# Two pieces of an output projection's weights are split inside the attention loop ahead of it

## What was changed

The third and the fourth piece of `oa0` are cast in units 5 and 7 of the sparse attention's loop and cut in units 6 and 8, and no longer after it. ScalarE does the cast between the exponentials of its unit and its copy of the transposed probabilities (line 1945); VectorE does the cut behind its own copy (line 1426).

```diff
 # vector_program, attention(a, out_dst), in the loop over u
                     if a == 0 and 4 <= u <= 7:
                         cut(first_piece("out0") + u - 4, first_piece("out0") + u - 3)
+                    if a == 1 and u in (6, 8):
+                        cut(first_piece("oa0") + u // 2 - 1, first_piece("oa0") + u // 2)
 # vector_program
-            mixed("oa", 3, first_piece("oa0"), 2)
+            mixed("oa", 3, first_piece("oa0"), 4)
 # scalar_program, attention(a, out_dst), in the loop over u
                     if a == 0 and 3 <= u <= 6:
                         cast(first_piece("out0") + u - 3, first_piece("out0") + u - 2)
+                    if a == 1 and u in (5, 7):
+                        cast(first_piece("oa0") + u // 2, first_piece("oa0") + u // 2 + 1)
 # scalar_program
             attention(1, 0)
             p0 = first_piece("oa0")
-            cast(p0 + 2, p0 + 8)
+            cast(p0 + 4, p0 + 8)
```

## The computation

```python
def second_block(x, mem, ...):
    for i in range(DEPTH_2):
        proj = x @ nsa_w_in[j]                                   # i == 0
        mix = nsa_mixer(proj[..., :-XA_WIDTH], ...)              # sparse attention, 12 heads
        xa = memory_cross_attention(xq, mk, mv).reshape(B, S, XA_WIDTH)      # 4 heads
        y = jnp.concatenate([mix, xa], -1) @ w_out[i]            # the output projection
        x = layer_norm(DEEPNORM_ALPHA * x + y, ln_g[i, 0], ln_b[i, 0])
        f = hier_moe(x, moe_w_grp[i], ..., moe_w_gate[i], moe_w_up[i], moe_w_down[i])
        x = layer_norm(DEEPNORM_ALPHA * x + f, ln_g[i, 1], ln_b[i, 1])
...
def hier_moe(x, ...):
    # top-1 of 4 groups, top-2 of its 4 experts: gate is 0 for all other experts
    hdn = silu(einsum('sd,edf->sef', xs, w_gate)) * einsum('sd,edf->sef', xs, w_up)
    return einsum('sef,efd->sd', hdn * gate[..., None], w_down)
```

## The kernel as it stood

| | before |
|---|---|
| median of three runs | 1193.88 us |
| the profiled execution's own time | 1190.37 us |
| its span in the profile | 1188.6 us |
| TensorE matmul, busy | 1073.5 us (90%) |
| VectorE, busy | 446.1 us (38%) |
| ScalarE, busy | 356.4 us (30%) |
| chain that ended last: TensorE / VectorE / DMA / ScalarE | 77% / 9% / 5% / 4% |
| attention of this layer (460 to 507 us), TensorE busy | 41.24 of 47.00 us |
| the same, ScalarE / VectorE busy | 34.46 / 30.87 us |
| the same, DMA | 2 GB/s |

### Profiler output for the unedited kernel

How to read it: one execution, slowest core, us unless ns; L and a number is a source line. 1 busy time by engine, 2 the same in 40 slices (tenths; PEclk the granted TensorE clock), 3 DMA queues, 4 the chain that set the end, 5 groups by cost and what they waited for, 6 DMA issues and landing times.

```text
span 1188.6 us, 15423 instructions
## 1 busy us (share of the span) xinstructions
PE 1073.5 (90%) x6103; PEld 719.0 (60%) x6103; DVE 446.1 (38%) x951; ACT 356.4 (30%) x706; POOL 122.7 (10%) x155
## 2 busy tenths in 40 slices
PE   5999999999998998987999999857898799999983
PEld 5967899998867786674444443325566444444431
DVE  4644556665466545663100000045555310000004
ACT  4454355554354545721100000014461110000000
POOL 0621011110001002411000000010141100000001
PEclk9999999999999998998999999977889899999997
DMA  9744665554445360097999999953409599999991
GB/s 338 184 142 146 220 192 189 166 213 161 171 167 172 109 214 4 2 330 266 396 393 393 393 392 393 400 203 116 147 18 333 206 395 394 393 393 392 393 400 62
DMA packets 148193, 296.96 MB, mean 250 GB/s; under 512 B 10974, under 2 KB 40846, under 8 KB 148110
## 3 DMA queue, kind: packets, MB, share of 16 engines
q1 hardware_dynamic: 146526, 290.08, 67.5%
q0 software_dynamic: 1584, 5.77, 1.2%
HBM read 294.58 MB, written 1.25 MB: 249 GB/s over the span
## 4 chain that ended last, share of the span: by engine, by line
PE 77%; DVE 9%; DMA 5%; ACT 4%; issue 2%; POOL 1%; PEldq 1%; POOLq 0%; DVEq 0%; SPq 0%; PEld 0%; ACTq 0%
PE ps L776 33%; PE ps L1114 17%; PE ps L1130 7%; PE ps L1099 5%; PE ps L1143 4%; DMA arena<-in_moe_w_up 2%; DMA w<-in_moe_w_up 2%; PE ps L878 2%; PE ps L847 2%; PE ps L857 1%; PE ps L770 1%; ACT ring L1932 1%; PE ps L1254 1%; ACT gain L1932 1%; PE ps L996 1%
## 5 line engine op out<-in xcount | busy, mean ns | idle before, releaser
L1318 DVE TENSOR_TENSOR plo<-w,phi 128x1024 fp32r<-128x1024 f32 (+1 forms) x143 | 174.8, 1235 | 166.9 <-ACT phi L1903 166.4
L1903 ACT CAST phi<-w 128x1024 fp32r<-128x1024 f32 (+1 forms) x143 | 145.0, 1029 | 178.4 <-PE ps L776 165.7
L1114 PE MATMUL ps<-w,arena 128*64 128x512 f32 x640 | 156.7, 594 | 10.8 <-DMA w<-in_moe_w_up 7.4
L776 PE MATMUL ps<-hTr,phi 128*128 128x256 f32 x448 | 129.0, 288 | 4.5 <-DVE yTr L1308 4.5
L776 PE MATMUL ps<-yTr,phi 128*128 128x256 f32 x448 | 128.7, 287 | 0.0
L776 PE MATMUL ps<-hTr,plo 128*128 128x256 f32 x448 | 128.6, 287 | 0.0
L776 PE MATMUL ps<-phi,hTr 128*128 128x512 f32 (+2 forms) x272 | 105.1, 386 | 6.3 <-DVE yTr L1308 6.3
L1114 PEld LDWEIGHTS ps<-w,arena 128*64 128x64 f32 x640 | 49.5, 137 | 99.6 <-issue 99.3
L776 PE MATMUL ps<-phi,yTr 128*128 128x512 f32 (+2 forms) x272 | 104.5, 384 | 3.4 <-issue 1.9
L1778 DVE COPY yT<-ps 128x512 f32<-128x512 f32 x16 | 11.1, 692 | 254.3 <-PE ps L1130 254.3
L1114 PE MATMUL ps<-arena 128*64 128x512 f32 x384 | 100.0, 594 | 0.0
(11 more groups left out here) (287 smaller groups left out, 1453.1 us busy)
## 6 DMA issues: line engine op xcount, KB each, us to landing
w<-in_moe_w_down SPq DMA_DIRECT2D x48, 1024.0 KB, 14.2
w<-in_moe_w_gate SPq DMA_DIRECT2D x40, 1024.0 KB, 14.3
w<-in_moe_w_up SPq DMA_DIRECT2D x40, 1024.0 KB, 16.3
arena<-in_moe_w_up SPq DMA_DIRECT2D x24, 1024.0 KB, 14.6
arena<-in_moe_w_gate SPq DMA_DIRECT2D x24, 1024.0 KB, 14.2
w<-in_w_up SPq DMA_DIRECT2D x22, 1024.0 KB, 7.7
arena<-in_moe_w_down SPq DMA_DIRECT2D x16, 1024.0 KB, 15.2
w<-in_w_out SPq DMA_DIRECT2D x6, 2048.0 KB, 8.1
```

What stands on the lines that cost most here:

```text
L776: ins_ = e.matmul(o, l[a], r[b], start=first and i == 0, stop=last and i == 2, skip_group_check=group)
L1114: ins_ = e.matmul(bank[64 * ee:64 * ee + 64, :], xgs[p % 2][:, o:o + 64], half_view(kind, p, ee, ab)[:, c, :], start=(k == 0), stop=(k == 7))
L1318: e.tensor_tensor(plo[:, 0:m], slots[u % 3][:, j * m:j * m + m], phi[:, 0:m].bitcast(F32), ALU.subtract).then_inc(s_cut)
L1903: e.copy(pieces[p % 4][0][:, 0:m], slots[u % 3][:, j * m:j * m + m]).then_inc(s_cast)
```

## Forecast, written ahead of the run

The prediction took the tight attention loop to bound the change, the possible gains lying off the path: 0 gained, 2.0 to 2.8 us lost, some perhaps absorbed, so 1.5 us more, 1195.4 us; 1188 to 1199 us in 8 cases of 10.

## Timing with the edit

Change in run time: +0.70%.

The change makes the kernel slower: a median of 1201.94 us over 15 runs beside 1194.85 us for the kernel before over 15 runs. The ratio is 1.0070 with a 95% interval of 1.0052 to 1.0089, that is 8.4 us (6.2 to 10.6 us); the medians themselves are 7.1 us apart.

A forecast was written before the change was run, and what follows sets the result against it.

The forecast's parts named there:

- The sign: Whole kernel: slower than before, 1.5 us on the median; slower by over 1% had chance 0.04, within 1% 0.93.
- a cut of 1.18 us fits there but for 0.4 us, so 0.8 us for two: Attention loop: VectorE idles 0.75 us ahead of the next unit's mask, so two cuts cost 0.8 us without slack.
- about 1.0 us in each of two units: Attention loop: each cast right ahead of ScalarE's copy, for which TensorE already waits 0.34 us, costs this; 2.0 us in all.
- Some may be absorbed, so I put 1.5 us: Attention loop: part of the 2.0 to 2.8 us lost may be absorbed, leaving 1.5 us on the median.
- the sum: Whole kernel: 0 gained, 2.0 to 2.8 us lost by casts and cuts in the attention loop.
- both counts: Projection start: removing 4.4 us of hidden work gains nothing; expert weights' ring: filling some 5 us sooner only lengthens DMA idleness.
- the strongest way to the other side: Experts' stage: earlier fill, 2 MB fewer there, gives back about 5 us, for 1189 us; faster by over 1% 0.03.

## Looking back

### Why the prediction was wrong

The prediction was 1195.4 us, 1.5 us above the kernel before; the change measured 8.4 us above it by the ratio, 1201.94 us in the median. The sign was right and the size was not.

**The step that failed: "a cut of 1.18 us fits there but for 0.4 us, so 0.8 us for two".** The cut was put at the length that it has after the loop, with no multiply on GpSimd, into an idle time of VectorE that is 0.75 us long. But in that very time GpSimd runs its multiply of the probabilities, 1.89 us, as the timeline of the kernel before shows:

```profile
475.90 1.89 POOL L2243 TENSOR_TENSOR ring<-ring,small 128x1024 f32<-128x1024 f32 x1 [1.91 <-DVE small L1419]
```

A cut that begins meanwhile ends some 1.08 us after the multiply does, so nearly all of its 1.22 us comes behind it. In the loop the two cuts took 2.61 and 2.47 us. The first held the next masks up by 1.70 us rather than 0.4 us. The second held up nothing in the profiled execution of the change, because TensorE ran at half clock there and its scores came later still; with TensorE held at the full clock by filler matmuls it cost some 1.7 us too. So the term should have been about 3.4 us where it was put at 0.8 us. This is the main cause of the outcome. With the same casts and cuts in the loop, but the cuts placed where GpSimd is idle, the cuts took 1.22 us each and the kernel stood 3.9 us above the kernel before (1.4 to 6.3 us), not 8.4 us (6.2 to 10.6 us); with no cut in the loop at all it stood 3.5 us above it.

The Trainium skill, "SBUF — State Buffer", section "Who interferes with whom", says this of the two engines: a VectorE instruction with two inputs in SBUF contends with a GpSimd instruction that reads SBUF, and whoever comes second is blocked, not slowed. The traces agree: three overlaps of 1.52, 1.38 and 0.79 us gave cuts of 2.61, 2.47 and 1.86 us, each 1.07 to 1.09 us more than its overlap, where a cut alone takes 1.22 us.

And it could have been read from the trace of the kernel before, whose first attention loop has cuts in it. Timeline of the kernel before, VectorE and GpSimd there:

```profile
86.53 1.04 POOL L2243 TENSOR_TENSOR ring<-ring,small 128x512 f32<-128x512 f32 x1 [3.08 <-DVE small L1414]
86.60 2.05 DVE L1318 TENSOR_TENSOR plo<-w,phi 128x1024 fp32r<-128x1024 f32 x1
...
89.74 1.22 DVE L1318 TENSOR_TENSOR plo<-w,phi 128x1024 fp32r<-128x1024 f32 x1
89.80 1.63 POOL L2243 TENSOR_TENSOR gain<-gain,small 128x256 f32<-128x256 f32 x1 [2.23 <-DVE small L1414]
```

A cut that starts while GpSimd is in its multiply takes 2.05 us; where the cut starts first it keeps its 1.22 us, and GpSimd's multiply, 0.61 us elsewhere in that loop, takes 1.63 us.

**The casts, "about 1.0 us in each of two units": right.** In the chain of the kernel after each stands with 0.93 us. TensorE waits for the copy behind the second; behind the first it doesn't, as it runs at half clock then, but with its clock held at full its wait there grew from 0.34 to 1.28 us. With the two casts alone in the loop the kernel stood 3.5 us above the kernel before (1.0 to 5.8 us), more than the 1.9 us of both, though these lie within what the runs resolve.

**"Some may be absorbed, so I put 1.5 us": wrong.** At the full clock nothing was. With TensorE's clock held at full by filler matmuls the loop took 5.4 us more than before, the fill's own 0.8 us taken off, and one cast and one cut measure 2.64 us in the trace, 5.3 us for two of each. The loop before, in which TensorE waits some 0.3 us in 6 us, left little slack to absorb with. Where something was absorbed, the second cut of the profiled execution, it vanished behind a TensorE at half clock: the stretch behind it, from the transposes at 490.50 to those at 499.26 us, took 8.76 us and not 6.07 us.

**The clock was not in the sum.** In the profiled execution the loop lost 8.3 us, some 2.9 us more than the 5.4 us of the work at the full clock, and TensorE ran at 1.2 GHz in two stretches, each behind a wait of over 2.5 us. One of those waits, of 2.87 us, was made by a cut and a cast. The other comes ahead of all that was moved and is in the kernel before too. The low clock behind it showed in the four profiled executions with moved pieces and no filler, and in neither of the two of the unchanged kernel; why isn't settled, and whether it belongs to the change stays open. The runs point at some part of the clock in the medians as well: the granted clock, averaged over an execution, had a median of 0.956 in 15 runs of the change beside 0.962 in 28 runs of the kernel before, timed in another series, and within the kernel before a run at 0.966 took 1189.22 us and one at 0.954 took 1200.36 us. How much of the 8.4 us is clock, and how much of that the longer waits brought about, no run here separates.

**What gains nothing: right on both counts.** The projection starts with the same 0.97 us of idle time and with its pieces ready, with or without the two casts and cuts behind the attention. The two transfers land during the attention (from 495 to 505 us), and once the other buffers are filled the DMA is idle for 17 us rather than 7 us ahead of the experts, and the experts' stage takes 251.2 us, as it did. So the strongest way to the other side, 5 us given back by the experts, didn't come. With the transfers held back until the attention's end, and casts and cuts left in the loop, the kernel still stood 6.4 us (3.8 to 9.0 us) above the kernel before.

### What to carry to other kernels

Before an instruction is put into an engine's idle time, look at what the other engines do in that same time, and take its length from a place where they do it too; here a VectorE subtraction with both inputs in SBUF doubled beside GpSimd's multiply. Work that is already hidden behind a busy engine is worth nothing when it is moved, and a place in a tight loop has a price. Transfers that are ready sooner help only if something waits for them: see first what restarts the queue once its buffers are full.

### What the runs showed of the hardware that had not been expected

- VectorE's subtraction of two SBUF tiles of 128x1024 (1.22 us alone) ended 1.07 to 1.09 us after the GpSimd multiply that was running when it began, for overlaps of 0.79, 1.38 and 1.52 us. Its copies of 128x512 from PSUM took 0.69 us whether the multiply ran beside the whole of one (at 474.25 us in the kernel after) or beside its first 0.25 us only (at 470.45 us with the waits filled).
- The granted clock behind the same wait of 2.5 us at the loop's start fell to 1.2 GHz in four of six executions without filler, the four with moved pieces, and stayed at 2.4 GHz in the two of the unchanged kernel. With 15 filler matmuls in that wait it stayed at 2.4 GHz in both kernels. That filler took 3.62 us, longer than the wait that it was to fill, and cost the loop 0.8 us.
